# One hand-written order for the last attention head's drain and the first recurrent head

**Profile.** The page is one execution under the profiler, slowest core; times in us unless marked ns, Lnnn a source line. Parts: engine busy times, 40 slices in busy tenths (PEclk is TensorE's granted clock), DMA queues, the critical chain, the costliest instruction groups (busy, mean ns, idle before and its releaser), DMA issues.

```text
span 1989.3 us, 30975 instructions
## 1 busy us (share of the span) xinstructions
PE 1963.8 (99%) x11928; PEld 1691.7 (85%) x11928; DVE 1057.6 (53%) x1618; ACT 737.9 (37%) x1158; POOL 64.8 (3%) x112
## 2 busy tenths in 40 slices
PE   8999998999999999999999999999999999999998
PEld 8777767888888888888899999999999799989886
DVE  5666766666525355552435555555576464444333
ACT  5433332333214233322335545555543243233222
POOL 2000000000002000000100000000000020000000
PEclk9999999999999999999999999999999999999999
DMA  6222211222232233323232222222222333323321
GB/s 174 75 64 74 63 53 53 80 76 71 84 112 96 85 96 88 91 85 117 77 104 75 75 75 75 70 79 65 75 67 83 96 86 94 96 84 95 106 96 53
DMA packets 244001, 167.24 MB, mean 84 GB/s; under 512 B 5293, under 2 KB 231701, under 8 KB 243910
## 3 DMA queue, kind: packets, MB, share of 16 engines
q1 hardware_dynamic: 242224, 160.98, 27.1%
q10 hardware_dynamic: 1286, 4.23, 0.7%
q0 software_dynamic: 400, 0.72, 0.1%
HBM read 163.81 MB, written 2.10 MB: 83 GB/s over the span
## 4 chain that ended last, share of the span: by engine, by line
PE 84%; issue 13%; DVE 1%; ACT 1%; DMA 1%; POOL 0%; SPq 0%; ACTq 0%; POOLq 0%; DVEq 0%
PE pj L1679 9%; PE pj L1681 9%; PE pj L1680 9%; PE pj L1214 6%; PE pj L1213 6%; PE pj L1215 6%; PE zz L1214 2%; PE zz L1213 2%; PE zz L1215 2%; PE zz L1270 2%; PE tr L1270 2%; PE zz L1272 2%; PE tr L1272 2%; PE tr L1271 2%; PE pj L1270 2%
## 5 line engine op out<-in xcount | busy, mean ns | idle before, releaser
L1998 DVE TENSOR_TENSOR w_lo<-raw,w_hi 128x1024 fp32r<-128x1024 f32 x299 | 365.3, 1222 | 297.3 <-ACT w_hi L635 292.6
L635 ACT ACTIVATE w_hi<-raw 128x1024 fp32r<-128x1024 f32 x299 | 314.6, 1053 | 214.4 <-PE tr L1272 140.0
L1679 PE MATMUL pj<-x_hi,w_hi 128*128 128x258 f32 (+1 forms) x1280 | 367.3, 287 | 0.0
L1680 PE MATMUL pj<-x_lo,w_hi 128*128 128x258 f32 (+1 forms) x1280 | 361.5, 282 | 0.0
L1681 PE MATMUL pj<-x_hi,w_lo 128*128 128x258 f32 (+1 forms) x1280 | 361.5, 282 | 0.0
L1213 PE MATMUL pj<-x_hi,w_hi 128*128 128x512 f32 x760 | 307.0, 404 | 0.0
L1214 PE MATMUL pj<-x_lo,w_hi 128*128 128x512 f32 x760 | 302.1, 397 | 0.0
L1215 PE MATMUL pj<-x_hi,w_lo 128*128 128x512 f32 x760 | 299.8, 394 | 0.0
L1680 PEld LDWEIGHTS pj<-x_lo,w_hi 128*128 128x128 f32 x1280 | 241.9, 189 | 0.8
L1679 PEld LDWEIGHTS pj<-x_hi,w_hi 128*128 128x128 f32 x1280 | 241.5, 189 | 1.1
L1681 PEld LDWEIGHTS pj<-x_hi,w_lo 128*128 128x128 f32 x1280 | 241.9, 189 | 0.0
(11 more groups left out here) (578 smaller groups left out, 3502.3 us busy)
## 6 DMA issues: line engine op xcount, KB each, us to landing
raw<-in_l_w_in_dram SPq DMA_DIRECT2D x113, 512.0 KB, 4.0
raw<-in_w_in_dram SPq DMA_DIRECT2D x64, 512.0 KB, 4.0
raw<-in_w_up_gate_dram SPq DMA_DIRECT2D x44, 512.0 KB, 3.8
raw<-in_l_w_out_dram SPq DMA_DIRECT2D x32, 512.0 KB, 3.3
raw<-in_w_down_dram SPq DMA_DIRECT2D x22, 512.0 KB, 3.3
raw<-in_w_proj_conv_dram SPq DMA_DIRECT2D x8, 512.0 KB, 3.7
raw<-in_w_proj_attn_dram SPq DMA_DIRECT2D x8, 512.0 KB, 3.7
raw<-in_w_out_dram SPq DMA_DIRECT2D x8, 512.0 KB, 3.4
```

The costliest lines, as they stand in the source:

```text
L635: act.activation(w_hi[:, slot], raw[:, slot], ACT.Copy).then_inc(hi_done, 1)
L1679: pe.matmul(dst, w_hi[:, slot, k, :], hi[:, k, tok], start=(k == 0), stop=False)
L1680: pe.matmul(dst, w_hi[:, slot, k, :], lo[:, k, tok], start=False, stop=False)
L1998: dve.tensor_tensor(w_lo[:, slot], raw[:, slot], w_hi[:, slot].bitcast(F32), ALU.subtract).then_inc(lo_done, 1)
```

**Old kernel.**

| what | value |
|---|---|
| time, median of 3 runs | 1992.64 us (1990.8 to 1994.12) |
| time of the profiled execution | 1991.04 us |
| its span on the core | 1989.3 us |
| TensorE matmul busy | 1963.8 us, 99% |
| VectorE busy | 1057.6 us, 53% |
| ScalarE busy | 737.9 us, 37% |
| mean granted TensorE clock | 0.996 |

**Computes.**

```python
p = h @ w_in                      # da_q, da_k, da_v, da_z, ml_qk, ml_v, ml_i, ml_f, ml_o, ml_z
o_a = softmax(q1 k1) v - lam * softmax(q2 k2) v          # causal, 8 heads
y_a = rmsnorm(o_a) * (1 - lam_init) * silu(da_z)
q, k = silu(causal_conv(ml_qk, width=4))                 # 4 heads, chunks of 128 tokens
num = (q k^T * D) v + inter * (q C_prev)                 # C, n, m: state carried over chunks
den = sum(q k^T * D) + inter * (q n_prev)
hm = num / max(|den|, exp(-m)) * sigmoid(ml_o)
y_b = rmsnorm(hm) * silu(ml_z)
y = concat(y_a, y_b) @ w_out
```

**Modification.** The two draining rounds and the first recurrent head are written out as one sequence on TensorE, ScalarE and VectorE. Six of the recurrent head's eight products are used as fills between attention steps and ahead of the recurrence, two follow it. The first recurrent head has its own selector, values, keys, state, normaliser and output-gate buffers. ScalarE makes three copies that VectorE made (two of turned values, one of the attention output). Transposes of the values and the spread of the mask row come ahead of the recurrence. The gate rows, built in one piece by VectorE after attention head 1, are built one row at a time in three of its steps. The loops over the other heads do what they did.

```diff
@@ buffers
+        m_sel0 = sb(w_, "m_sel0", [GROWS, P], F32R)
+        m_c0 = sb(again(W, 212096 - 187488), "m_c0", [P, NT - 1, VW])
+        a_ = again(A, KD * T * 4)
+        m_enm0 = sb(a_, "m_enm0", [P, T])
+        m_nb0 = sb(a_, "m_nb0", [P, NT - 1, P])
+        a_ = [A[0], m_cvin0_end, A[2]]
+        m_v0 = sb(a_, "m_v0", [P, NT, VW])
+        m_kd0 = sb(again(B, KD * T * 4), "m_kd0", [P, 2, NT, P])
+        m_to0 = sb(again(B, (KD + 4) * T * 4), "m_to0", [P, 2, T])
...
@@ ScalarE: the drain and the first recurrent head
-            head(HD, 0, proj=False)
-            head(HD + 1, 1, proj=False, prev=False)
+            def taken(b):
+                finished(M_0 + b)
+                src = pj[:, (M_0 + b) % 2, :]
+                if b < 2:
+                    act.activation(m_cvin0[:, b, KW - 1:KW - 1 + T], src, ACT.Copy).then_inc(ML["conv_in"], 1)
+                elif b < 4:
+                    act.activation(m_vT0[:, b - 2, :], src, ACT.Copy).then_inc(ML["v"], 1)
+                else:
+                    act.activation(m_to0[:, b - 4, :], src, ACT.Tanh, scale=0.5).then_inc(ML["tanh_o"], 1)
...
+            h6, h7 = HD - 2, HD - 1
+            softmax(h6, NT - 1)
+            split(M_0 + 3)
+            softmax(h7, 0)
+            taken(0)
+            split(M_0 + 4)
+            softmax(h7, 1)
+            taken(1)
+            square_o(h6)
+            split(M_0 + 5)
+            softmax(h7, 2)
+            taken(2)
+            split(M_0 + 6)
+            taken(3)
+            round_head(h6)
+            softmax(h7, 3)
+            split(M_0 + 7)
+            taken(4)
+            for v, src in enumerate((rb, aux)):
+                act.wait_ge(ML["vturned"], v + 1)
+                act.activation(m_v0[:, :, v * P:(v + 1) * P], src[:, 0, :].rearrange("p (c n) -> p c n", c=NT),
+                               ACT.Copy).then_inc(ML["vtok"], 1)
+            act.wait_ge(ML["spread"], 1)
+            for c in range(NT):
+                ins = act.activation(m_kd0[:, 1, c, :], zz[:, 0, c * P:(c + 1) * P], ACT.Exp, bias=acol[:, c, 0:1])
+            ins.then_inc(ML["dmask"], 1)
+            square_o(h7)
+            act.activation(o_sb[:], oo[:, 0, :], ACT.Copy).then_inc(DA["o"], 1)
+            conv_tanh(0)
+            conv_tanh(1)
+            split(M_0 + 8)
+            taken(5)
+            act.wait_ge(ML["spread"], 3)
+            act.activation(m_enm0[:], oo[:, 0, :], ACT.Exp, scale=-1.0).then_inc(ML["enm"], 1)
...
@@ TensorE
-            head(HD, 0, proj=False)
-            head(HD + 1, 1, proj=False, prev=False)
+            def fill(b, middle=None, at=KD // 2):
+                product(M_0 + b, 0, 8, pj[:, (M_0 + b) % 2, :], xh, xl, middle=middle, at=at)
...
+            h6, h7 = HD - 2, HD - 1
+            pe.wait_ge(DA["v"], HD)
+            fill(0)
+            scores(h7, 0, 1)
+            turn_probs(h6, NT - 1)
+            times_v(h6, NT - 2, 0)
+            pe.wait_ge(DA["zs"], HD)
+            fill(1)
+            scores(h7, 1, 1)
+            turn_probs(h7, 0)
+            times_v(h6, NT - 1, 0)
+            pe.wait_ge(ML["conv_in"], 1)
+            fill(2)
+            pe.wait_ge(DA["vtok"], HD)
+            sums(h6)
+            scores(h7, 2, 1)
+            turn_probs(h7, 1)
+            times_v(h7, 0, 1)
+            pe.wait_ge(ML["conv_in"], 2)
+            fill(3)
+            spread_rows(odg_hi, odg_lo, DA["diag"], HD - 1, DA["spread"])
+            scores(h7, 3, 1)
+            turn_probs(h7, 2)
+            times_v(h7, 1, 1)
+            pe.wait_ge(ML["v"], 1)
+            fill(4)
+            turn_probs(h7, 3)
+            times_v(h7, 2, 1)
+            pe.wait_ge(DA["y"], HD - 1)
+            v_turn0(0, rb)
+            pe.wait_ge(DA["mean"], HD - 1)
+            v_turn0(1, aux)
+            pe.wait_ge(ML["rows"], 1)
+            pe.wait_ge(DA["exp"], HD * NT * 2)
+            pe.matmul(zz[:, 0, :], m_sel0[:], r_nm[:], start=True, stop=True)
+            for c in range(NT):
+                ins = pe.matmul(zz[:, 0, c * P:(c + 1) * P], ident_b[:], mask_ge[:], start=False, stop=(c == NT - 1),
+                                skip_group_check=True)
+            ins.then_inc(ML["spread"], 1)
+            times_v(h7, 3, 1)
+            pe.wait_ge(ML["v"], 2)
+            fill(5)
+            pe.wait_ge(ML["qk"], 2)
+            for c in range(NT):
+                ch = slice(c * P, (c + 1) * P)
+                ins = pe.matmul(zz[:, 1, ch], m_kT[:, ch], m_qT[:, ch], start=True, stop=True)
+            ins.then_inc(ML["products"], 1)
+            pe.wait_ge(ML["vtok"], 1)
+            for t in range(NT):
+                ins = pe.transpose(rb[:, 0, t * P:(t + 1) * P], m_kT[:, t * P:(t + 1) * P], ident[:])
+            ins.then_inc(ML["kturned"], 1)
+            pe.wait_ge(DA["probsT"], HD * NT)
+            pe.matmul(tt[:, 0, :], m_sel0[:], r_iw[:], start=True, stop=True).then_inc(ML["spread"], 1)
+            pe.wait_ge(DA["o"], HD)
+            pe.matmul(oo[:, 0, :], m_sel0[:], r_mt[:], start=True, stop=True).then_inc(ML["spread"], 1)
+            pe.wait_ge(ML["vtok"], 2)
+            sums(h7)
+            pe.wait_ge(ML["ktok"], 1)
+            pe.wait_ge(ML["dmask"], 1)
+            for c, dst in enumerate((zz, tt, oo)):
+                if c == 1:
+                    pe.wait_ge(ML["weights"], 2)
+                if c == 2:
+                    pe.wait_ge(ML["enm"], 1)
+                pe.matmul(dst[:, 0, 0:VW], m_kd0[:, 0, c, :], m_v0[:, c, :], start=True,
+                          stop=True).then_inc(ML["update"], 1)
+            pe.matmul(rb[:, 0, :], ones[:], m_qw[:, 1, :], start=True, stop=True)
+            for c in range(NT):
+                pe.matmul(zz[:, 1, c * P:(c + 1) * P], m_v0[:, c, P:2 * P], m_qw[:, 1, c * P:(c + 1) * P],
+                          start=(c == 0), stop=False, skip_group_check=True)
+            pe.wait_ge(ML["state"], 1)
+            for c in range(1, NT):
+                ins = pe.matmul(rb[:, 0, c * P:(c + 1) * P], m_nb0[:, c - 1, :], m_qw[:, 0, c * P:(c + 1) * P],
+                                start=False, stop=(c == NT - 1), skip_group_check=True)
+            ins.then_inc(ML["den"], 1)
+            for c in range(NT):
+                ch = slice(c * P, (c + 1) * P)
+                ins = pe.matmul(zz[:, 0, ch], m_v0[:, c, 0:P], m_qw[:, 1, ch], start=True, stop=(c == 0))
+                if c:
+                    ins = pe.matmul(zz[:, 0, ch], m_c0[:, c - 1, 0:P], m_qw[:, 0, ch], start=False, stop=True)
+            ins.then_inc(ML["num"], 1)
+            for c in range(1, NT):
+                ch = slice(c * P, (c + 1) * P)
+                ins = pe.matmul(zz[:, 1, ch], m_c0[:, c - 1, P:2 * P], m_qw[:, 0, ch], start=False, stop=(c == NT - 1),
+                                skip_group_check=True)
+            ins.then_inc(ML["num"], 1)
+            pe.wait_ge(ML["tanh_o"], 1)
+            fill(6, lambda: spread_rows(odg_hi, odg_lo, DA["diag"], HD, DA["spread"]))
+            pe.wait_ge(ML["tanh_o"], 2)
+            fill(7)
...
@@ VectorE: gate rows, in three steps of attention head 1
-            def gate_rows():
-                for r in (r_iw, r_mt, r_nm):
-                    ins = dve.memset(r[:].bitcast(F32), 0.0)
-                link(ins)
-                for r, row in ((r_iw, g_iw), (r_mt, g_mt), (r_nm, g_nm)):
-                    ins = dve.tensor_copy(r[0:HM, :], row[:])
-                link(ins)
-                for r, row in ((r_iw, g_iw), (r_mt, g_mt), (r_nm, g_nm)):
-                    ins = dve.tensor_tensor(r[32:GROWS, :], row[:], r[0:HM, :].bitcast(F32), ALU.subtract)
-                link(ins)
+            def gate_rows(r, row):
+                link(dve.memset(r[:].bitcast(F32), 0.0))
+                link(dve.tensor_copy(r[0:HM, :], row[:]))
+                link(dve.tensor_tensor(r[32:GROWS, :], row[:], r[0:HM, :].bitcast(F32), ALU.subtract))
...
+                    if b < 3 and prev and not prev2:
+                        if b == 0:
+                            dve.wait_ge(G["step"], GATE_STEP["weights"])
+                        gate_rows(*((r_iw, g_iw), (r_mt, g_mt), (r_nm, g_nm))[b])
...
@@ VectorE: the drain and the first recurrent head
-            head(HD, 0, proj=False)
-            head(HD + 1, 1, proj=False, prev=False)
+            h6, h7 = HD - 2, HD - 1
+            copy_turned(h6, NT - 2)
+            combine(h6, NT - 1)
+            gate_z(h7, 1)
+            split(M_0 + 3)
+            dve.memset(m_cvin0[:, :, 0:KW - 1], 0.0)
+            dve.memset(m_v0[:, :, 2 * P:VW], 1.0)
+            dve.tensor_tensor(m_sel0[:], ident[0:GROWS, 0:1].to_broadcast([GROWS, P]),
+                              ident[0:GROWS, 32:33].to_broadcast([GROWS, P]), ALU.add).then_inc(ML["rows"], 1)
+            maxima(h7, 0)
+            copy_turned(h6, NT - 1)
+            combine(h7, 0)
+            split(M_0 + 4)
+            maxima(h7, 1)
+            copy_turned(h7, 0)
+            combine(h7, 1)
+            split(M_0 + 5)
```

(209 more changed lines are left out.)

124 lines of the change are left out of this document (38 added, 86 removed).

**Forecast.** TensorE was taken to bound the stretch: 14.6 us of idleness and slow clock plus 2.4 us for the gate rows made a 17.0 us ceiling (1975.6 us); less 4 us given back, 13 us, so 1979.5 us, range 1975.5 to 1985.5.

**Effect.** Run time went down by 0.98%.

| what | before | after |
|---|---|---|
| time, median of 4 runs | 1992.09 us | 1973.06 us (1971.6 to 1974.54) |
| ratio, 95% interval | | 0.9902 (0.989 to 0.9915) |
| span of the profiled execution | 1989.3 us | 1969.9 us |
| TensorE matmul busy | 1963.8 us | 1956.7 us |
| VectorE busy, ScalarE busy | 1057.6, 737.9 us | 1055.7, 739.9 us |

In the profiled executions the difference is 19.4 us, and it can be placed.

A forecast was written before the change was run, and what follows sets the result against it.

The forecast's parts named there:

- TensorE bounds the stretch: Last attention head's drain to end of first recurrent head, 266 to 353 us: TensorE mostly busy, 10.1 us idle to win.
- The slow clock costs about 4.5 us: Between 266 and 353 us, granted clocks of 0.99, 0.88 and 0.95 cost about 0.2 + 2.6 + 1.7 = 4.5 us.
- About 4 us are given back to new waits: In the changed stretch: unmeasured estimates of 1 us, 1 us and 2 us taken off the 17.0 us ceiling.
- the state's chain: First recurrent head: VectorE's in-order chain, 0.69 us of it the normaliser's broadcast, makes TensorE wait; about 1 us given back.
- the state updates: First recurrent head: about 1 us given back to waiting ahead of these, not measured.
- the other hand-overs: Remaining hand-overs in the changed order: 2 us given back over them, not measured.
- The selector, which TensorE waited for, is made early: VectorE's selector, 0.29 us of work behind the last output, is made early, so TensorE need not wait for it.
- ScalarE's copies shorten VectorE's chain: Drain and first recurrent head: ScalarE takes three VectorE copies; no separate size given.
- The gate rows are worth 2.4 us: Early in the attention: spreading them should remove TensorE's 2.4 us wait for probabilities.
- A late split could hold up each fill: A weight split behind a waiting instruction delays eight fills, 2.4 us each, 19.2 us: 1994.8 us; slower by over 0.2%: 0.03.
- the clock's term: The slow-clock share of the winnable time between 266 and 353 us, about 4.5 us.

**Why the prediction fell short.**

The main cause is that TensorE no longer waits in the last attention head's drain and in the first recurrent head, because independent products now stand between its dependent steps. That stretch took 84.09 us before and 68.50 after, with the same matmuls: 10.08 us of idleness and 5.51 us of slower running are gone. With the products put back between the attention steps where they used to stand, the splits and copies of the other engines in the order that goes with them, and the rest as changed, the stretch took 76.78 us, and four groups of waits returned with their old lengths (2.3, 0.9, 0.9 and 0.5 us). The place of the products thus carries 8.3 of the 15.6 us.

Point by point:

- *TensorE bounds the stretch, and its idle time and slow clock are what can be won.* Borne out: the forecast counted 10.1 us of idleness, and all 10.08 us went.
- *The slow clock costs about 4.5 us.* Too small by 1.0 us: the same work ran 5.51 us longer before. At a granted clock of 0.50 (from 291.15 to 297.98 and from 318.45 to 321.87 us) TensorE was busy 6.23 and 3.42 us, and half of that, about 4.8 us, is the clock's; the runs don't place the other 0.7 us. With idle matmuls put into three of the old kernel's waits the kernel became 2.9 us (0.8 to 4.6) faster, and its mean clock over the whole kernel was 0.996 to 0.999 in ten executions, against 0.994 to 0.997 in thirteen without them: waits do cost time a second time, through the clock. How much they cost differs from one execution to the next: behind the same unfilled waits of 0.9 and 1.9 us four scores took 2.08 us in the old kernel's profile, and 1.13 us in that of the old kernel with its selector made early. The Trainium skill, in "TensorE: Matmul & The Clock Gate", Part 1, describes two states of the clock, 1.2 and 2.4 GHz; the trace agrees, with granted clocks of 0.50 and 1.00 and steps of 0.43 and 0.23 us for the same 128x512 matmul.
- *About 4 us are given back to new waits.* This is the step that failed. After the change TensorE has not one wait between 40 and 345 us. The time set down for the state's chain, the state updates and the other hand-overs was a guess, not a reading, and without it the sum would have been 1975.6 us. The forecast held that TensorE has only the denominators' first products to do while VectorE makes the new state; the change puts the numerators' first products there as well. The two kept TensorE at work from 317.62 to 319.37 us, and the state was done at 319.18; the denominators' alone ended at 318.48, about 0.7 us too early. Ahead of the state updates stand the sums of the last attention head, from 315.05 to 315.98 us, and the weighted keys were done at 315.93. At the other hand-overs, priced at 2 us, there is no wait either.
- *The selector, which TensorE waited for, is made early.* The wait went, but that is not why. With only the selector moved ahead in the old kernel no difference could be measured (ratio 0.9985 to 1.0005), and TensorE waited 1.7 us for the last attention output and 1.0 us for the keys instead. The new order puts the last output behind the recurrence and turns the values into the bank before it; that this is what removed the wait was argued from the order and not tried alone.
- *ScalarE's copies shorten VectorE's chain.* The forecast gave them no price of their own. Put back on VectorE they cost 3.1 us of the stretch: a wait of 0.9 us for the keys, and a clock of 0.93 and 0.73 in the ten microseconds behind it. So the new order has hardly any room to spare.
- *The gate rows are worth 2.4 us.* Nearly: with them built in one piece again the wait of 2.4 us is back and the stretch begins 2.14 us later, itself unchanged.
- *A late split could hold up each fill.* It did not: there is no wait at a fill. The danger is real, though: with the products in their old places and two VectorE copies behind weight splits TensorE waited 2.4 and 1.5 us for those copies, and the kernel took 1984.57 us, against 1980.91 with the copies ahead of the splits and the scales ahead of the maxima.

The 1.6 us by which the profiles differ beyond 15.6 + 2.15 us is a stretch of low clock far behind the change, which the profile of before has and that of after has not; such stretches come and go between runs, so this part is luck of the profiled execution. Without the 4 us given back the forecast's sum would still lie 2.5 us above the measured 1973.06: about 1 us of that is the clock's term, and the rest has the size of one such stretch. What is not separated: the 15.6 - 8.3 = 7.3 us that the products' place does not explain belong to the recurrent head's order, its own buffers and the copies together; the copies alone, taken back in the new order, cost 3.1 us. The buffers were not tried alone, since the order needs them.

**What to carry to other kernels.**

On an engine that bounds the kernel, price a wait at more than its length, and with a wide range: here 10.1 us of waiting went with 5.5 us of slower matmuls over the whole stretch, but a single wait of 2.4 us was followed by none in two profiles, and waits of 1.1 us in all by 2.0 us in another. Drains and first rounds are where fills are missing; independent products that must be done anyway are the best fill, one to each dependent step, and the splits and copies of the other engines must be ordered so that what TensorE waits for next comes first. Before moving the instruction that a wait is put down to, ask what stands behind it: the next releaser may end at nearly the same time.

**What the runs showed of the hardware.**

The clock fell behind short waits, but not behind each of them, and now and then without any. In the kernel before, the granted clock was 0.61 from 290 to 295 us, about waits of 0.9 and 1.9 us; with those filled it was 1.00 there, and 0.68 from 305 to 310 us, behind waits of 0.9 and 0.7 us that had left it at 1.00 in the kernel before. With the selector made early and the waits of 0.9 and 1.9 us left as they were, it was 0.99 from 290 to 295 us and 0.67 from 295 to 300. Which wait is followed by low clock thus changes from run to run. The wait of 2.4 us near 84 us was followed by a clock of 0.91 (80 to 100 us) in two profiles, and by 1.00 in two others that have the same wait.

A window of 20 us with a clock of 0.91 or 0.92 also turns up far from any changed instruction, in one place or another of most of these profiles: at 1580 us in that of before, between 680 and 720 us in five of the experiments', none in that of after. TensorE was busy 20.00 of 20.00 us in each of the five. One such window costs about 20 x 0.09 = 1.8 us, as much as the smaller effects here, so those were read from the length of their own stretch and not from the total.
